# Second norm vector and qkv bias loaded as 4 KB rows and spread by TensorE

## What was changed

The two broadcasts of the bias into `bqkv` become two loads of one 4 KB row each, into partitions 0 and 64 of the same tile. The broadcast of the norm vector becomes a load of one 4 KB row into partition 0 of `gain_b`, issued after dot product 32. TensorE multiplies a row of ones with these rows, so that they stand in all partitions of the PSUM tile `mid`: the bias after halo row 64, once `mid` has been read by the last own turn, and the norm vector after row 100. ACT copies each from PSUM to its tile ahead of diagonals 76 and 112. The semaphore `bs_ready` is renamed `rows_copied` and counts all of these copies.

```diff
--- before.py
+++ after.py
@@ -327,13 +327,15 @@
                     kv = SLOTS * HD + 2 * HD * z
                     sp.dma_start(halo_bias[at, :], qkv_bias[z, kv:kv + 2 * HD].partition_broadcast(OWN)) \
                         .then_inc(sem("attn_loaded"), 16)
-                    sp.dma_start(bqkv[at, :], qkv_bias[z].partition_broadcast(OWN)).then_inc(sem("attn_loaded"), 16)
+                    sp.dma_start(bqkv[OWN * z:OWN * z + 1, :], qkv_bias[z:z + 1, :]).then_inc(sem("rows_loaded"), 16)
                     sp.dma_start(sink[at, :], sinks[z].partition_broadcast(OWN)).then_inc(sem("attn_loaded"), 16)
                 sp.wait_ge(sem("mid_ready"), 6)
                 for r in range(2):
                     sp.dma_start(mask[HD * r:HD * r + 1, :], key_mask).then_inc(sem("mask_loaded"), 16)
                     sp.dma_start(out_row[OWN * r:OWN * r + 1, :], rows[1:2, 512 * r:512 * r + 512]) \
                         .then_inc(sem("mask_loaded"), 16)
+                sp.wait_ge(sem("dot_done0"), HALO_AT + TOPK)
+                sp.dma_start(spread_row[:, :], peer_gain[1:2, :]).then_inc(sem("gain_loaded1"), 16)
             sp.dma_start(xres[:, :], x_main).then_inc(sem("x_loaded"), 16)
             sp.dma_start(xe, x_prev).then_inc(sem("xe_loaded"), 16)
             for c in range(NSPLIT):
@@ -370,8 +372,6 @@
                 elif i == D_Q1 + 2:
                     sp.wait_ge(sem("kv_mm"), 4)
                 sp.dma_start(dst[:, :], stream[NSPLIT + i]).then_inc(loaded, 16)
-            sp.wait_ge(sem("dot_done0"), 2 * OWN_ROWS)
-            sp.dma_start(gain_b[:, :], peer_gain[1].partition_broadcast(P)).then_inc(sem("gain_loaded1"), 16)
             sp.wait_ge(sem("out_ready"), 1)
             for half in range(2):
                 sp.dma_start(out[:, 512 * half:512 * half + 512], x2c[OWN * half:OWN * half + OWN, :]) \
@@ -444,7 +444,7 @@
 
             pool.wait_ge(sem("cols_loaded"), 16)
             pool.wait_ge(sem("rowsum_ready"), 2)
-            pool.wait_ge(sem("bs_ready"), 2)
+            pool.wait_ge(sem("rows_copied"), 2)
             sums = [rowsum[:, g, :].unsqueeze(1).broadcast_to([P, FT_GROUP, P]) for g in range(GROUPS)]
             for g in range(GROUPS):
                 ft = slice(FT_GROUP * g, FT_GROUP * (g + 1))
@@ -570,7 +570,7 @@
                         for half in range(2):
                             act.wait_ge(sem("row_spread"), half + 1)
                             nc.scalar.copy(bs_b[:, 4 * half:4 * half + 4, :].rearrange("p g i -> p (g i)"), accs[half]) \
-                                .then_inc(sem("bs_ready"), 1)
+                                .then_inc(sem("rows_copied"), 1)
                     if c == NV - 2:
 
                         act.wait_ge(sem("rowsum_mm"), 1)
@@ -638,7 +638,15 @@
             def own_attention(v):
 
 
-                if v == 80:
+                if v == 76:
+                    for half in range(2):
+                        act.wait_ge(sem("row_spread"), 4 + half + 1)
+                        nc.scalar.copy(bqkv[:, 512 * half:512 * half + 512], mids[half]).then_inc(sem("rows_copied"), 1)
+                elif v == 112:
+                    for half in range(2):
+                        act.wait_ge(sem("row_spread"), 6 + half + 1)
+                        nc.scalar.copy(gain_b[:, 512 * half:512 * half + 512], mids[half]).then_inc(sem("rows_copied"), 1)
+                elif v == 80:
                     act.wait_ge(sem("x1_own"), 1)
                     nc.scalar.activation(pb[5], x1c, ACT.Square, accum_out=ss[:, 6:7]).then_inc(sem("ss_ready"), 1)
                 elif v == 84:
@@ -896,7 +904,7 @@
                         .then_inc(sem("xn0_ready"), 1)
                 else:
                     dve.wait_ge(sem("x2_twin"), 2)
-                    dve.wait_ge(sem("gain_loaded1"), 16)
+                    dve.wait_ge(sem("rows_copied"), 6)
                     link(nc.vector.scalar_tensor_tensor(mid[:, :], mid[:, :], rstd[:, 5:6], gain_b[:, :],
                                                         ALU.mult, ALU.mult))
 
@@ -1066,7 +1074,8 @@
                 folded_transposed("x1o", 2, 0)
                 dve.wait_ge(sem("attn_root"), 1)
                 link(nc.vector.reciprocal(rstd[:, 6:7], root[:, 6:7]))
-                dve.wait_ge(sem("attn_loaded"), 16 * 6)
+                dve.wait_ge(sem("attn_loaded"), 16 * 4)
+                dve.wait_ge(sem("rows_copied"), 4)
                 for h in range(2):
                     at = slice(256 * h, 256 * h + 256)
                     dve.wait_ge(sem("q_proj"), h + 1)
@@ -1184,7 +1193,7 @@
             def mix_sums():
 
                 pe.wait_ge(sem("mix_folded"), 2)
-                pe.wait_ge(sem("bs_ready"), 2)
+                pe.wait_ge(sem("rows_copied"), 2)
                 for half in range(2):
                     at = slice(4 * half, 4 * half + 4)
                     last = nc.tensor.matmul(accs[half], ones[:, :], rowsum[:, at, :].rearrange("p g i -> p (g i)"),
@@ -1451,7 +1460,19 @@
 
 
                 x_, kv = x1T[:, 0, :, :, :], direct(D_KV, 256)
-                if v == 66:
+                if v == 64:
+                    pe.wait_ge(sem("rows_loaded"), 16 * 3)
+                    pe.wait_ge(sem("dot_done0"), TOPK * (OWN_TURNS[-1] + 1))
+                    for half in range(2):
+                        for z in range(2):
+                            at = slice(OWN * z, OWN * z + 1)
+                            mm = nc.tensor.matmul(mids[half][OWN * z:OWN * z + OWN, :], ones[at, 0:OWN],
+                                                  bqkv[at, 512 * half:512 * half + 512], start=True, stop=True)
+                        mm.then_inc(sem("row_spread"), 1)
+                elif v == 100:
+                    pe.wait_ge(sem("rows_copied"), 4)
+                    spread("gain_loaded1", mids)
+                elif v == 66:
                     folded_transposed("x1_own", x1c, "x1o")
                     pe.wait_ge(sem("ss_ready"), 2)
                     nc.tensor.matmul(pb[5][:, 0:1], twin[:, :], ss[:, 6:7], start=True, stop=True).then_inc(sem("ss_twin"), 1)
@@ -1495,7 +1516,7 @@
                         at = slice(OWN * z, OWN * z + 1)
                         nc.tensor.matmul(pb[7][OWN * z:OWN * z + OWN, :], ones[at, 0:OWN], out_row[at, :],
                                          start=True, stop=False)
-                    pe.wait_ge(sem("dot_done0"), 2 * OWN_ROWS)
+                    pe.wait_ge(sem("rows_copied"), 6)
                     for r in range(2):
                         for z in range(2):
                             at = slice(HD * r, HD * r + 1)
```

## What the kernel has to compute

```python
def peer_layer(h, w_query, keys_1, keys_2, expert_u, expert_v):
    """PEER: 8 retrieval heads, product keys, top-16 single-neuron experts per head."""
    ...
    def token_block(args):
        xc, ic, gc = args
        u_sel = expert_u[ic]
        a = jax.nn.gelu(jnp.einsum('td,thkd->thk', xc, u_sel)) * gc
        v_sel = expert_v[ic]
        return jnp.einsum('thk,thkd->td', a, v_sel)
...
def window_sink_attention(h, w_qkv, b_qkv, q_gain, k_gain, sinks, w_o, b_o):
    ...
    qkv = h @ w_qkv + b_qkv
    ...
def reference(x, mix_norm_g, ffn_norm_g, ...):
    for i in range(DEPTH):
        h = rmsnorm(x, mix_norm_g[i])
        ...  # i = 0: x = x + chunk_gmlp(h, ...); i = 1: x = x + window_sink_attention(h, ...)
        h = rmsnorm(x, ffn_norm_g[i])
        x = x + peer_layer(h, peer_w_query[i], ...)
    return x
```

## The kernel as it stood

| | |
|---|---|
| time, median of 3 runs | 871.01 us (870.72 to 875.55) |
| span of the profiled execution, core 5, the slowest | 869.9 us |
| spans of the 8 cores in it | 850.6 to 869.9 us |
| PE busy | 555.6 us (64%) |
| DVE busy | 492.5 us (57%) |
| ACT busy | 220.5 us (25%) |
| POOL busy | 421.1 us (48%) |
| moved by DMA | 270.63 MB, mean 311 GB/s |

### Profiler output for the unedited kernel

One profiled execution on the slowest core, in us unless ns is written; L12 is line 12 of the kernel. 1 busy time (PEld: TensorE's weight loads), 2 busy tenths in 40 slices (PEclk: granted clock), 3 DMA queues, 4 the chain that ended last, 5 costly groups with the idle time before them and its releaser, 6 DMA issues. The chain is left out here.

```text
span 869.9 us, 8279 instructions; the slowest of 8 cores (850.6 to 869.9 us)
## 1 busy us (share of the span) xinstructions
PE 555.6 (64%) x2855; PEld 217.5 (25%) x2855; DVE 492.5 (57%) x1107; ACT 220.5 (25%) x463; POOL 421.1 (48%) x447
## 2 busy tenths in 40 slices
PE   3999999855574443533444478977775555554656
PEld 1457975433221010100000023312342010000101
DVE  4766999575767685867765400200359464553431
ACT  4755964223111201121120122310321202102010
POOL 6207600074565655655556756352037755554153
PEclk9899999988875555555555599999987655555558
DMA  9999889999999999999999999697999999999697
GB/s 262 328 332 332 308 288 311 345 321 276 349 332 329 319 319 330 316 324 324 341 330 317 328 320 327 222 303 239 315 313 324 334 322 325 294 327 317 228 317 255
DMA packets 62228, 270.63 MB, mean 311 GB/s; under 512 B 7364, under 2 KB 7748, under 8 KB 58348
## 3 DMA queue, kind: packets, MB, share of 16 engines
q0 software_dynamic: 55824, 202.76, 71.6%
q1 hardware_dynamic: 6364, 67.36, 23.7%
HBM read 269.83 MB, written 0.26 MB: 310 GB/s over the span
## 5 line engine op out<-in xcount | busy, mean ns | idle before, releaser
L486 POOL DMA_INDIRECT arena<-in_u_table,arena x192 | 183.1, 954 | 292.8 <-DVE arena L1028 140.8
L1438 PE MATMUL acc<-raw,arena 128*64 128x512 f32 x424 | 168.4, 883 | 135.3 <-DMA raw<-in_v_table,arena 129.2
L1028 DVE SCALAR_TENSOR_TENSOR arena<-arena,mid 128x1024 f32<-128x1024 f32 x128 | 156.0, 1219 | 126.0 <-DMA arena<-in_u_table,arena 125.2
L1438 PE MATMUL acc<-arena 128*64 128x512 f32 x344 | 134.3, 867 | 104.8 <-DMA arena<-in_v_table,arena 102.5
L498 POOL DMA_INDIRECT raw<-in_v_table,arena x106 | 101.3, 955 | 60.5 <-PE acc L1438 28.3
L695 ACT ACTIVATE arena<-arena 128x4 f32<-128x4 f32 x48 | 9.9, 205 | 407.3 <-DVE arena L1028 407.3
L498 POOL DMA_INDIRECT arena<-in_v_table,arena x86 | 81.4, 947 | 37.2 <-issue 17.3
L762 DVE TENSOR_TENSOR wsp<-raw,wsp 128x2048 bf16<-128x2048 f32 x36 | 86.6, 2440 | 20.1 <-ACT wsp L529 20.1
L1438 PEld LDWEIGHTS acc<-raw,arena 128*64 128x64 f32 x424 | 32.4, 176 | 260.8 <-issue 214.2
L1028 DVE SCALAR_TENSOR_TENSOR arena<-arena,pair 128x1024 f32<-128x1024 f32 x48 | 58.5, 1218 | 33.2 <-DMA arena<-in_u_table,arena 32.7
L1438 PEld LDWEIGHTS acc<-arena 128*64 128x64 f32 x344 | 25.3, 174 | 202.3 <-issue 176.1
(11 more groups left out here) (273 smaller groups left out, 610.9 us busy)
## 6 DMA issues: line engine op xcount, KB each, us to landing
raw<-in_stream SPq DMA_DIRECT2D x25, 2048.0 KB, 16.2
wsp<-in_stream SPq DMA_DIRECT2D x5, 2048.0 KB, 20.3
arena<-in_u_table,arena POOLq DMA_INDIRECT x192, 17.8
raw<-in_stream SPq DMA_DIRECT2D x4, 512.0 KB, 8.9
raw<-in_v_table,arena POOLq DMA_INDIRECT x106, 18.9
arena<-in_v_table,arena POOLq DMA_INDIRECT x86, 18.4
xres<-in_x_main SPq DMA_DIRECT2D x1, 512.0 KB, 5.9
arena<-in_mix_main POOLq DMA_DIRECT2D x1, 512.0 KB, 14.3
```

What stands on the lines that cost most here:

```text
L486: pool.indirect_dma_start(u_rows[g % U_RING], None, u_tables[layer], bass.IndirectOffsetOnAxis(ap=expert[:, r, k:k + 1], axis=0)) \
L1028: nc.vector.scalar_tensor_tensor(u_rows[g % U_RING], u_rows[g % U_RING], 1.0, x_, ALU.mult, ALU.mult, accum_out=dots[:, r, k:k + 1]).then_ ...
L1438: mm = nc.tensor.matmul(acc_[OWN * half:OWN * half + OWN, :], diag[v % DIAGS], v_row(layer, v)[:, 512 * half:512 * half + 512], start=laye ...
```

## Measured

Run time stayed within half a per cent, down by 0.44%.

Over 14 runs of each the median is 868.94 us after the change and 873.41 us before it. The ratio is 0.9956, with a 95% interval of 0.9941 to 0.9970. On the 871.01 us of before this is 3.8 us less (2.6 to 5.1 us), a time of 867.2 us. The forecast was 2.5 us less. Ratios, and the mean spans of cores further down, leave out executions in which the cores of one die ran at a lower granted clock.

What follows compares the result with a forecast made beforehand. Transfers were taken to bound the kernel where the change acts, except in the halo's row additions, where PE is busy. From 871.0 us, 3.5 + 0.5 - 1.5 = 2.5 us saved gave 868.5 us, range 864 to 872.5 us.

Steps and rivals of the forecast that it cites:

- The traffic: At the loads of qkv bias and second norm vector: 1.01 MB less moved saves about 1.8 us each, 3.5 us together.
- The wait of DVE for the norm vector: Before the second norm vector lands: removing DVE's 4.1 us wait saves only 0.5 us beyond the traffic.
- The matmuls and copies: Among the halo's row additions: up to 7.0 us of PE and 2.4 us of ACT, 1.5 us on the path.
- The counter-case of 874.5 us: At the halo's row additions, PE without slack pays all 7.0 us of matmuls; none of the wait comes back.

## Looking back

### Why the prediction was right, and where a term was off

The prediction was 868.5 us, 2.5 us less than before, as the sum of 3.5 us of traffic saved, 0.5 us of the wait beyond it and 1.5 us of new work on the path. Measured were 3.8 us less (2.6 to 5.1) and a median of 868.94 us, within the forecast range of 864 to 872.5 us. No effect at all (871.0 us) would have been in that range too, so the hit alone says little for the sum.

The main cause is the traffic: 1.03 MB fewer (270.63 to 269.60 MB) pass DMA engines that are 0.96 to 1.01 busy where the two loads were, before the change and after it. What shows that bytes set the time is what happens when bytes are added to the changed kernel: 2.1 MB late in the kernel, which nothing waits for, made it 9.5 us longer (plus or minus 2.9), and 4.2 MB early 15.4 us (plus or minus 2.1). That these prices, 4.5 and 3.7 us per MB, hold for as little as 1 MB is not shown, and the last paragraph of this section says why the size of the gain is open.

- The traffic was forecast at 3.5 us, from 1.01 MB at the 293 and 296 GB/s of the two stretches. The direction holds. By the prices of the added bytes the term is 2.4 + 1.9 = 4.3 us, but these are differences to the first comparison's ratio of 0.9956, and the interval of the late price, 3.1 to 5.9 us, also holds the 3.4 us of a megabyte at the forecast's rates.
- The wait of DVE for the norm vector, 4.1 us on the slowest core, was counted at only 0.5 us beyond the traffic. It is worth little: with the broadcast of the vector merely issued earlier the wait was gone, the first dot product on that core started 6.2 us earlier, the last one 0.3 us later, and the kernel took 1.0017 (0.9993 to 1.0040) of before. The measurement leaves at most 0.6 us of gain. The Trainium skill, in DMA: Bandwidth & Descriptors, section Issuing engines are not separate DMA queues, says that transfers issued by different engines run on the same 16 DMA engines and interleave. The traces agree: with SyncE's bytes put back and the wait gone, the first dot product, which needs a U row issued by GpSimd, came 7.10 us after the experts were picked (mean of the 8 cores of one execution), and 5.63 us without these bytes.
- The matmuls and copies were counted at 1.5 us on the path, of up to 7.0 us of PE. The 7.0 us took the matmul records one after the other, though the four in the trace of before start from 164.6 to 166.0 us and so overlap; in the changed kernel all twelve took 3.9 us of PE. With each done four times the kernel was 6.3 us longer (plus or minus 3.0), which is 2.1 us for one set, or 1.4 us by the 17.2 us of PE that the repeats really added. Both are near the forecast of 1.5 us. But in the mean span of the eight cores the repeats cost nothing (1.5 us less than before).
- The counter-case of 874.5 us had all 7.0 us of matmuls on the path and nothing of the wait coming back. The first half failed, as PE's added work was 3.9 us and at most about half of it was paid; the second half came out about as it said.

By these terms the sum is 4.3 less 1.4 to 2.1, so 2.2 to 2.9 us less, compatible with the measured 3.8 us (2.6 to 5.1), with an uncertainty of about 1 us in each term.

What stays open is the size of the gain. With only the bias loaded as rows the kernel took 1.0006 (0.9978 to 1.0034) of before, with only the norm vector 0.9976 (0.9950 to 1.0001). On another chip the whole change took 1.0016 (0.9977 to 1.0054), an interval that does not touch the first one, and the changed kernel with just the removed bytes put back 0.9980 (0.9951 to 1.0008), where the prices above ask for 4.3 us more than the whole change. Measured from 1.0016 instead of 0.9956 the added bytes would cost 2.0 us per MB late and 2.4 us early, and one set of matmuls 0.3 us. On that chip cores 0 to 3 gained 2.8 us with the change and lost 2.6 us again with the bytes (standard errors about 0.6), and cores 4 to 7, with the slowest core, showed neither; over all eight it is 1.1 us (0.8) and 1.3 us (0.9). So it is shown that bytes on these queues cost time and that the wait did not, while the 3.8 us on the slowest core rest on the first comparison alone.

### What to carry to other kernels

Where the DMA engines are busy all the time, as here at 0.96 to 1.01, count bytes before waits: removing a wait of 4.1 us by issuing the same bytes earlier brought nothing. A row that all partitions need cost 4 KB of transfer and 2 us of TensorE here instead of 512 KB, a good exchange only while TensorE has some slack. For effects of a few tenths of a per cent, enlarging one cost four or eight times shows that it counts, since the plain undoing of a part was lost in the spread of the runs. Dividing the result back is less safe: the price hangs on the ratio that it is measured from (3.7 or 2.4 us per MB for the same run), and the small amount put back did not cost its share.

### What was not expected of the hardware

A megabyte added to DMA queues that were already full cost 3.7 us (3.2 to 4.2) in the first retrieval by the slowest core, and 3.2 us by the mean of the eight cores; at the kernel's mean of 311 GB/s it is 3.2 us. The added traffic was not hidden.

Matmuls with a contraction of one row took 587 ns for 512 columns of fp32 per record, and two of them for different halves of the output partitions overlapped: 8 records in 1.93 us, where 4 for all partitions took 1.98 us. When the records of the bias were repeated four times, with a granted clock of 0.56 from 490 to 520 us, the same record took 898 ns in the median.
